# A fused transformer and expert kernel: two high parts of weights made earlier, other banks for normed tokens and one cross attention output, another order of ring slots, and the last two expert pairs reordered

### What is the reference?

```python
def second_block(x, mem, positions, ...):
    h = x
    for i in range(DEPTH):
        u = rms_norm_2(h, norm_mix[i])
        z, xbc, dt_raw, q_a, c_kv, k_rope, gate_ssd, gate_mla = split_cols(u @ w_in[i], IN_SPLITS)
        y_ssd = ssd_branch(z, xbc, dt_raw, ...) @ w_ssd_out[i]
        y_mla = mla_branch(q_a, c_kv, k_rope, positions, ...) @ w_mla_out[i]
        merged = jax.nn.sigmoid(gate_ssd) * y_ssd + jax.nn.sigmoid(gate_mla) * y_mla
        h = h + merged @ w_o[i]
        h = h + memory_cross_attention(rms_norm_2(h, norm_xattn[i]), rms_norm_2(mem, norm_mem[i]), w_xq[i], w_xkv[i], w_xo[i])
        h = h + hierarchical_moe(rms_norm_2(h, norm_moe[i]), w_router_group[i], b_router_group[i], ...)
    return rms_norm_2(h, norm_final)

def memory_cross_attention(h, mem, w_xq, w_xkv, w_xo):
    q = (h @ w_xq).reshape(b, s, XA_HEADS, XA_HEAD_DIM)          # 4 heads of 256
    k, v = jnp.split(mem @ w_xkv, 2, axis=-1)                    # each reshaped to 4 heads
    sc = jnp.einsum('bshd,bmhd->bhsm', q, k).astype(jnp.float32) * XA_HEAD_DIM ** -0.5
    pr = jax.nn.softmax(sc, axis=-1).astype(v.dtype)
    o = jnp.einsum('bhsm,bmhd->bshd', pr, v).reshape(b, s, XA_HEADS * XA_HEAD_DIM)
    return o @ w_xo

def hierarchical_moe(h, w_rg, b_rg, w_re, b_re, w_gate, w_up, w_down):
    ...                                                          # top 2 of 8 experts in one of 4 groups
    hg = jnp.einsum('td,edf->tef', t, w_gate)
    hu = jnp.einsum('td,edf->tef', t, w_up)
    act = jax.nn.silu(hg) * hu * combine[:, :, None]
    y = jnp.einsum('tef,efd->td', act, w_down)
```

### What does the change do?

Two calls of `hi_upto` make one more high part earlier, for `yb0` and for `ys0`. The four jobs that hold the transposed normed tokens (`h`) move from the product banks to banks 4 to 6 and bank 7; the output of the fourth head (`xO`, 3) moves from bank 7 to banks 4 to 6. The router's weights no longer get a high copy; the two ring slots that overlay the first high and low slots come ninth and tenth in the ring (counted from 0) and wait for an earlier unit. For the last two pairs, the sum of the pair before comes ahead of the transposition instead of behind it.

```diff
@@ -191,7 +191,6 @@
     G += [("y", 6), ("y", 7)]
     for n in ("wp0", "wp1", "xv0"):
         gemm(n)
-    G += [("h", j) for j in range(4)]
     for n in ("xk1", "xq0", "xq1", "xv1", "xo0", "xo1"):
         gemm(n)
 
@@ -223,8 +222,10 @@
         O += [("Y", i)]
     W += [("ys1", 0), ("ys1", 1)]
     ends[("ys1", 1)] = max(i for i, u in enumerate(units) if u[0] == "ys1")
-    W += [("xS", 0), ("xT", 0), ("xS", 1), ("xT", 1), ("xS", 2), ("xS", 3), ("xT", 2), ("xT", 3)]
-    O += [("xO", h) for h in range(4)]
+    W += [("h", 0), ("h", 1), ("h", 2)]
+    O += [("h", 3)]
+    W += [("xS", 0), ("xT", 0), ("xS", 1), ("xT", 1), ("xS", 2), ("xS", 3), ("xT", 2), ("xT", 3), ("xO", 3)]
+    O += [("xO", h) for h in range(3)]
     W += [("m", 0), ("m", 1), ("m", 2)]
     O += [("m", 3)]
     W += [("rtt", 0), ("ds", 0), ("cn", 0), ("od", 0), ("pT", 0), ("ws", 0)]
@@ -444,9 +445,11 @@
         assert a[0] <= early
         slots = [early + 8 * KB * i for i in range(5)]
         slots += [base + 80 * KB, base + 96 * KB]
-        slots += [base + 8 * KB * i for i in (1, 2, 0)]
+        slots += [base + 8 * KB * i for i in (1, 2)]
+        slots += [base + 8 * KB * i for i in (3, 6)]
+        slots += [base]
         slots += [base + 8 * KB * i for i in (4, 7, 5, 8)]
-        slots += [base + 8 * KB * i for i in (3, 6)] + [base + 72 * KB, base + 88 * KB]
+        slots += [base + 72 * KB, base + 88 * KB]
         ring = [at(f"ring{i}", o, [P, UW])[:, :] for i, o in enumerate(slots)]
 
 
@@ -533,12 +536,14 @@
                     sp.wait_ge(weights_used, UNIT["wp1"][-1] + 1)
                 if n == 5:
                     sp.wait_ge(weights_used, UNIT["xv1"][-1] + 1)
-                if 7 <= n < 10:
+                if n in (7, 8):
                     sp.wait_ge(lo_ready, NU - 9 + n)
-                if n == 10:
+                if n == 9:
+                    sp.wait_ge(weights_used, NU - 3)
+                if n == 11:
+                    sp.wait_ge(lo_ready, NU)
+                if n == 12:
                     sp.wait_ge(weights_used, NU - 1)
-                if n == 14:
-                    wait_full(sp, ("rtt", 0))
                 if n >= NRING:
                     held, which_part, _ = RING[n - NRING]
                     sp.wait_ge(sem(("first_used", "gu_full", "y_full")[which_part]), held + 1)
@@ -585,7 +590,8 @@
             for n in range(NU - 1):
                 lo(n, WIDTH[n] // 2 if n < NSHARE else WIDTH[n])
             pool.wait_ge(sem("sml_loaded"), 16)
-            pool.wait_ge(hi_ready, NU)
+            pool.wait_ge(raw_loaded[(NU - 1) % NRAW], 16 * ((NU - 1) // NRAW + 1))
+            pool.wait_ge(weights_used, NU - 3)
             pool.tensor_tensor(wr[:, :, :],
                                raw[:, (NU - 1) % NRAW, 0:288].rearrange("p (k e) -> p k e", e=36),
                                D("g_moe").unsqueeze(2).to_broadcast([P, 8, 36]), ALU.mult).then_inc(lo_ready, 1)
@@ -600,7 +606,7 @@
 
             def hi_upto(last):
 
-                while made[0] <= min(last, NU - 1):
+                while made[0] <= min(last, NU - 2):
                     n = made[0]
                     act.wait_ge(raw_loaded[n % NRAW], 16 * (n // NRAW + 1))
                     if n >= NSPL:
@@ -729,7 +735,7 @@
             act.dma_start(npost[:, :], npost_d).then_inc(sem("npost_loaded"), 16)
             for t in range(TT):
                 act.dma_start((mem0, mem1)[t][:, :], mem_d[:, t, :]).then_inc(sem("mem_loaded"), 16)
-            hi_upto(UNIT["ya0"][0] + 2)
+            hi_upto(UNIT["yb0"][1])
             hi_parts("or", 8, 0)
             act.wait_ge(sem("mem_loaded"), 32)
             for t in range(TT):
@@ -907,6 +913,7 @@
                     scan_unit(*unit)
                 if i in (3, 5, 7):
                     y_hi(i // 2 - 1)
+            hi_upto(UNIT["ys0"][2])
             y_square(7)
             hi_upto(UNIT["ys0"][2] + 2)
             y_hi(3)
@@ -2744,10 +2751,12 @@
                     code_rows()
                 if j + 2 - j % 2 < NT:
                     gather(j // 2 + 1, j % 2)
+                if j >= NT - 2:
+                    combine(j - 1)
                 act_transposed(j)
                 if j == 1:
                     residual_in()
-                if j:
+                if 0 < j < NT - 2:
                     combine(j - 1)
                 down(j)
                 if j == 0:
```

### What does the profiler show before the change?

One profiled execution on the slowest core, in us unless ns is written; L12 is line 12 of the kernel. 1 busy time (PEld: TensorE's weight loads), 2 busy tenths in 40 slices (PEclk: granted clock), 3 DMA queues, 4 the chain that ended last, 5 costly groups with the idle time before them and its releaser, 6 DMA issues.

```text
span 1013.7 us, 19307 instructions
## 1 busy us (share of the span) xinstructions
PE 968.4 (96%) x7747; PEld 800.9 (79%) x7748; DVE 569.0 (56%) x1381; ACT 427.8 (42%) x652; POOL 516.9 (51%) x403
## 2 busy tenths in 40 slices
PE   5999999999999999999999998999989999999985
PEld 4878989989989999999978898979977655555542
DVE  7886667676564746764339983331224755554542
ACT  5465345435455765655454544334433211112212
POOL 3657655465986977766677549888642000000000
PEclk9999999999999999999999999999999999999997
DMA  7656442344565644342443235669256999999993
GB/s 286 212 206 246 167 145 106 104 140 173 193 257 195 209 172 160 125 153 100 164 166 114 95 115 177 235 246 360 94 210 256 420 419 420 418 420 418 421 420 145
DMA packets 33060, 230.20 MB, mean 227 GB/s; under 512 B 3792, under 2 KB 3920, under 8 KB 5840
## 3 DMA queue, kind: packets, MB, share of 16 engines
q1 hardware_dynamic: 31248, 220.88, 57.1%
q10 hardware_dynamic: 1728, 8.13, 2.2%
HBM read 275.66 MB, written 3.67 MB: 276 GB/s over the span
## 4 chain that ended last, share of the span: by engine, by line
PE 79%; DVE 9%; DMA 3%; ACT 3%; POOL 3%; issue 2%; ACTq 0%; DVEq 0%; SPq 0%
PE ps L2084 9%; PE ps L2085 9%; PE ps L2086 9%; PE ps L2031 8%; PE ps L2033 8%; PE ps L2032 8%; PE ps L2707 8%; PE ps L2719 4%; PE ps L2646 3%; POOL wlo L582 3%; DMA ring<-in_experts 2%; PE ps L2735 2%; PE ps L2151 1%; ACT whi L609 1%; PE ps L2166 1%
## 5 line engine op out<-in xcount | busy, mean ns | idle before, releaser
L582 POOL TENSOR_TENSOR wlo<-raw,whi 128x512 fp32r<-128x512 f32 (+1 forms) x397 | 515.8, 1333 | 248.9 <-ACT whi L609 248.8
L2084 PE MATMUL ps<-xhi,whi 128*128 128x256 f32 x896 | 260.7, 291 | 6.2 <-POOL wlo L582 4.9
L609 ACT ACTIVATE whi<-raw 128x2048 fp32r<-128x2048 f32 (+4 forms) x112 | 207.6, 1856 | 134.6 <-PE ps L2033 63.2
L2085 PE MATMUL ps<-xhi,wlo 128*128 128x256 f32 x896 | 253.8, 283 | 0.0
L2086 PE MATMUL ps<-xlo,whi 128*128 128x256 f32 x896 | 253.7, 283 | 0.0
L2084 PEld LDWEIGHTS ps<-xhi,whi 128*128 128x128 f32 x896 | 172.1, 192 | 9.1 <-POOL wlo L582 5.6
L2085 PEld LDWEIGHTS ps<-xhi,wlo 128*128 128x128 f32 x896 | 172.2, 192 | 1.3 <-issue 1.0
L2086 PEld LDWEIGHTS ps<-xlo,whi 128*128 128x128 f32 x896 | 172.0, 192 | 0.0
L2031 PE MATMUL ps<-whi,xhi 128*128 128x512 f32 (+3 forms) x330 | 130.5, 396 | 3.1 <-DVE xlo L1102 2.4
L2033 PE MATMUL ps<-whi,xlo 128*128 128x512 f32 (+3 forms) x330 | 125.9, 382 | 0.0
L2032 PE MATMUL ps<-wlo,xhi 128*128 128x512 f32 (+3 forms) x330 | 125.7, 381 | 0.0
(11 more groups left out here) (474 smaller groups left out, 1356.3 us busy)
## 6 DMA issues: line engine op xcount, KB each, us to landing
ring<-in_experts SPq DMA_DIRECT2D x144, 1024.0 KB
raw<-in_weights SPq DMA_DIRECT2D x112, 1024.0 KB, 4.8
x<-in_x SPq DMA_DIRECT2D x2, 512.0 KB, 4.6
mem<-in_mem ACTq DMA_DIRECT2D x2, 512.0 KB, 8.7
mem_parts<-xhi ACTq DMA_DIRECT2D x1, 1024.0 KB, 4.5
mem_parts<-xlo ACTq DMA_DIRECT2D x1, 1024.0 KB, 8.0
xhi<-mem_parts ACTq DMA_DIRECT2D x1, 1024.0 KB, 4.9
xlo<-mem_parts ACTq DMA_DIRECT2D x1, 1024.0 KB, 11.4
```

The costliest lines, as they stand in the source:

```text
L582: ins = pool.tensor_tensor(wlo[:, j, c], raw[:, j, c], whi[:, j, c].bitcast(f32), ALU.subtract)
L609: act.activation(whi[:, n % NSPL, 0:w], raw[:, n % NRAW, 0:w], ACT.Copy).then_inc(hi_ready, 1)
L2084: mm(o_, wh[:, k, cc], hi[:, k0 + r0 + k, :], start=first, stop=False, skip_group_check=True)
L2085: mm(o_, wl[:, k, cc], hi[:, k0 + r0 + k, :], start=False, stop=False, skip_group_check=True)
```

### How long did it take before?

| what | before |
| --- | --- |
| median of three runs | 1019.09 us |
| the profiled execution's own time | 1017.23 us |
| its span | 1013.7 us |
| TensorE busy | 968.4 us (96%) |
| VectorE, ScalarE, GpSimd busy | 56%, 42%, 51% |
| mean granted clock of TensorE | 0.991 of full speed |
| moved by DMA | 230.20 MB, 227 GB/s on average |
| moved by DMA from 760, 770, 780 us, 10 us each | 239, 173, 424 GB/s |
| moved by DMA from 820 to 980 us | 419 to 420 GB/s |

### What happened to the run time?

Change in run time: -1.1%.

| what | before | after |
| --- | --- | --- |
| median of four runs each | 1017.94 us (1016.63 to 1021.56) | 1003.99 us (1002.95 to 1007.52) |
| ratio after / before | | 0.9889, 95% interval 0.9861 to 0.9916 |
| the profiled execution's own time, its span | 1017.23 us, 1013.7 us | 1007.52 us, 1005.4 us |
| mean granted clock, profiled execution | 0.991 | 0.991 |
| mean granted clock, the other executions of after | | 0.997, 0.996, 0.997 |

TensorE is busy for the same time, so what went is its idle time. By the ratio the change took off 11.3 us of 1017.94, with an interval from 8.6 to 14.1 us. The medians above differ by 14.0 us, but 23 executions of the kernel before, made later beside the experiments, had a median of 1015.5 us, which is 11.5 us above 1003.99: this text goes by the ratio.

The account below looks back on a forecast made before the run. TensorE, busy 96% of the span, was taken as the bound. Terms 1.7 + 2.7 + 1.3 + 2.5 + 2.1 + 0.3 = 10.6 us, lowered to 9.6 for smaller waits turning up, gave 1009.5 us, range 1004.5 to 1015.

Parts of the forecast that it names:

- The wait before `yb0`: Before `yb0`, TensorE's wait for GpSimd goes: 1.7 us.
- The wait before `ys0`: Before `ys0`, TensorE's wait for GpSimd, idle 3.97 us until it could start the low part, goes: 2.7 us.
- Normed tokens in banks of their own: After the normed tokens are transposed, TensorE's wait goes because `xk1` no longer shares their banks: 1.3 us.
- The wait in cross attention: In cross attention, a 2.9 us wait and some 2.3 us of slower matmuls go; of these 5.2 us, 2.5 are kept.
- the pessimistic case of the forecast: Clock drops again near 761 us, GpSimd late after `ys0`, early expert loads delay the last raw weights: 1020.5 us.
- So this wait goes: At the last expert pair's load, TensorE's 2.1 us wait goes; two earlier loads are worth 2.5 us each.
- Last pairs reordered: In the last two expert pairs, a wait for the gate is swapped against one for the transposed copy: 0.3 us.

### Why was the prediction right in its direction and cause, and wrong about the expert stream?

The forecast was 9.6 us less, which made 1009.5 us of the 1019.09 us of the kernel before. By the ratio of 0.9889 the change took 11.3 us off, which makes 1007.8 us of the same 1019.09; the median of 1003.99 us as measured is half a microsecond below the forecast range of 1004.5 to 1015. The main cause is that TensorE no longer waits for the low parts of the weights before `yb0` and `ys0`, the products of the retention and state space outputs. GpSimd makes a low part only once ScalarE has made the high part, and the change has ScalarE make those two earlier. With the two high parts made where they had been, and all else changed, the kernel took 1013.03 us at a ratio of 0.9970 to the kernel before. So 8.2 of the 11.3 us hang on those two lines, with an interval of 3.4 us either way.

Point by point, each with what the forecast gave it:

- **The wait before `yb0`, forecast 1.7 us.** The wait of 1.7 us is gone and the trace gained 2.1 us by 257 us. With this part alone taken back the kernel took 2.7 us more, and a square of ScalarE near 596 us came 2.8 us later in the trace. Right.
- **The wait before `ys0`, forecast 2.7 us.** The wait is gone and the trace gained 3.1 us. By subtraction of the two runs it is worth some 5.5 us, with a wide interval; with the difference of their clocks taken out (table below) 3.1 us are left. Right.
- **Normed tokens in banks of their own, forecast 1.3 us.** In the two traces 1.9 us were gained in that stretch, 1.3 us of it the wait; with their old banks alone put back, 1.5 us in the trace and 3.0 us by the ratio. Right.
- **The wait in cross attention, forecast 2.5 us: 2.9 us of waiting and 2.3 us of lower clock go, and 2.7 us come back as a smaller wait.** Mis-sized: 1.1 us in the profiled executions, and 2.1 us by the ratio when only the fourth output's bank was put back. The wait of 2.9 us went and one of 1.8 us for the next low part came, where 2.4 us had been expected. In the profiled execution half clock followed it just as it had followed the old one, and the sum had counted that as gone; only the pessimistic case of the forecast had it return. It costs 1.7 us by the rows below, (0.40 + 0.45) x 2 us before, and not 2.3. The stretches around it, before and then after:

```profile
752.00:754.00 2.00, 0.18 (x1) 0.00 (x0) 0.00 (x0) 2.00 (x2) 0.17 (x1) 1.00 0.98 414
754.00:756.00 2.00, 0.89 (x4) 0.84 (x5) 0.69 (x1) 0.24 (x1) 2.00 (x2) 1.00 1.05 446
756.00:758.00 2.00, 2.00 (x7) 1.57 (x7) 0.00 (x0) 0.35 (x1) 2.00 (x3) 0.60 0.98 414
758.00:760.00 2.00, 2.00 (x7) 1.57 (x6) 0.69 (x1) 2.00 (x2) 0.79 (x1) 0.55 0.44 139
```

```profile
756.00:758.00 2.00, 0.36 (x2) 0.00 (x0) 0.69 (x1) 0.00 (x0) 2.00 (x2) 1.00 0.65 270
758.00:760.00 2.00, 1.86 (x6) 1.51 (x7) 0.00 (x0) 0.00 (x0) 0.71 (x2) 0.72 0.43 74
760.00:762.00 2.00, 2.00 (x7) 1.52 (x6) 0.00 (x0) 0.00 (x0) 0.00 (x0) 0.50 0.93 393
```

  (Columns: us, then busy time and instructions of PE, PEld, DVE, ACT and POOL, then the granted clock, the DMA share and GB/s. Where PE is busy for 0.18 or 0.36 of 2 us, the rest is the wait.) Its root is neither bank nor GpSimd: the raw weights stood in SyncE's list behind an expert load that waits for the end of the product `xv1`, and ScalarE waited 6.21 us for them before it could make the high part. With the two expert loads put behind them the wait and the half clock were gone and the kernel took 1001.13 us. It was so in the kernel before too (6.23 us), whose two low parts the forecast had read as made back to back: there the second started at 760.12 us, 1.33 us after the first had ended. After the change they are back to back, from 748.06 to 758.08 us.
- **"So this wait goes", forecast 2.1 us at the last pair's load.** This is the step that failed. The wait is 2.0 us. Two reasons hold together. The expert weights stream through a ring of 18 slots, and TensorE's progress itself frees them, so a gain upstream moves loads and matmuls alike; with both high parts late, and the kernel 8.2 us dearer, this wait was 2.7 us and no shorter. And the two loads started early bought no lasting lead, since all slots were full by 784 us, before the first expert step freed one (174 and 295 GB/s for 4 us each). With the old order of slots put back the kernel took 0.4 us more, and the wait was 2.6 us. The stage gained 0.95 us in all. The chain of waits at the last pair, before (start, us, what) and after:

```profile
963.73 24.22 DMA ring<-in_experts
...
988.08 3.29 PE ps L2707 x32
991.37 3.06 PE ps L2615 x6
994.43 1.91 PE ps L2707 x32
```

```profile
956.88 23.25 DMA ring<-in_experts
...
980.27 3.21 PE ps L2714 x32
983.49 3.13 PE ps L2622 x6
986.62 1.86 PE ps L2714 x32
988.48 1.13 PE ps L2742 x4
989.61 0.28 PE ps L2698 x2
```

  (Lines 2615 and 2622 hold the same matmuls of a constant, whose result is not used. Both kernels issue them to keep TensorE busy, here between the two halves of the gate and up products, and they count as busy time.)
- **Last pairs reordered, forecast 0.3 us.** In the second chain the sum of the pair before (line 2742) stands straight behind the last gate matmuls and ahead of the transposition (2698), inside the time in which the gate is computed. From the last gate matmuls (994.43 and 986.62 us) to the first scaled copy of their result (1000.63 and 992.34 us) it is 6.20 us before and 5.72 after: 0.5 us. The exchange that was forecast is there: the kernel before waits for the gate, as the line below has it, and this wait is gone, while those for the transposed copy `aT` grew from 0.8 to 1.8 us. This rests on the traces; it was not undone alone.

```profile
PE ps L2691 <- DVE ac L1904: 1.9, 2, 1.0
```

That the two traces differ by 9.6 us without their different starts, which is the forecast to the tenth, is luck: cross attention and the expert stream gave 1.4 and 1.2 us less than forecast, the other terms 1.5 us more, and the forecast had taken 1.0 us off its sum of 10.6 without a row for it.

**What the forecast did not have.** It counted waits at one clock. In the profiled executions the clock fell three times ahead of the tail, both before and after (near 302, 756 and 988 us, and near 300, 758 and 980 us), for 1.7 us each, so the 9.6 us between them hold no clock. Executions of the kernel before with the same mean granted clock are 8 to 10 us longer than those after: at 0.991 spans of 1013.7, 1014.2 and 1014.5 us against 1005.4, at 0.996 five spans from 1009.8 to 1011.4 us against 1001.7. Among the 23 executions of before that were made beside the experiments 0.001 of mean clock goes with 0.80 us. With this the spans of all runs can be put at the clock of the changed kernel, an estimate that is good to about 1 us:

| kernel | mean span, mean clock | dearer than the changed kernel, by the ratio | at equal clock | forecast |
| --- | --- | --- | --- | --- |
| changed kernel | 1002.5 us, 0.9952 | | | |
| before, 23 executions | 1013.3 us, 0.9925 | 11.3 us | 8.6 us | 9.6 us |
| both high parts late | 1010.6 us, 0.9909 | 8.2 us | 4.7 us | 4.4 us |
| that for `yb0` alone late | 1005.4 us, 0.9936 | 2.7 us | 1.6 us | 1.7 us |
| normed tokens in their old banks | 1004.1 us, 0.9945 | 3.0 us | 1.0 us | 1.3 us |
| fourth output in its old bank | 1005.6 us, 0.9935 | 2.1 us | 1.7 us | 2.5 us |
| ring slots and router's weights as before | 1004.1 us, 0.9932 | 0.4 us | 0.0 us | 2.1 us |
| two expert loads behind the raw weights | 999.7 us, 0.9950 | 4.7 us less | 3.0 us less | |

At equal clock the waits cost their length and little else, and the parts add up: 4.7 + 1.0 + 1.7 + 0.0 us, with the 0.5 us of the reordering, make 7.9 of the 8.6 us. The rest of the 11.3 us is clock, some 2 us for the difference of 0.9925 and 0.9952. That fewer waits are the reason for the higher clock fits the run with both high parts late, whose ten executions had 0.991 on average, but four executions of after are few, and the other parts of the change may share in it.

The Trainium skill, in "DMA: Bandwidth & Descriptors" (Specifications), gives 435 GB/s as the ceiling of the 16 ports into the core's memory. The 418 to 421 GB/s at which the expert stream runs here from 829 to 980 us lie just below it. The same table gives some 358 GB/s as the limit of one core at the chip's main memory (HBM), which this trace exceeds; here the measurement decides. That within that stage only fewer bytes, or a queue that never runs dry, would help is argued from this; no run here tests it.

### What carries over to other kernels?

Where an engine makes operands ahead for a busy TensorE, look for the call that stands behind an unrelated wait in program order, on the queue of the loads too. Moving it was free here as far as the runs show, and each removed wait was worth about its length, and more where half clock had followed it. Where a ring of loads is released by the consumer, earlier loads helped here only until the ring was full; count the slots before pricing them at the bandwidth. Price a removed wait only up to the next operand that then comes late.

### What did the runs show of the hardware?

Several waits of TensorE of under 3 us were followed by half clock, 1.2 instead of 2.4 GHz, for about 3.4 us, which costs 1.7 us. It was so behind 2.9, 1.8 and 2.0 us of waiting near 755, 757 and 979 us, but not surely. The same wait of 1.9 us near 300 us was followed by it in the traces of before and after and not in that of the kernel with the old order of slots:

```profile
302.00:304.00 2.00, 2.00 (x11) 2.00 (x10) 1.23 (x4) 2.00 (x6) 2.00 (x3) 0.50 0.91 385
```

```profile
302.00:304.00 2.00, 2.00 (x19) 2.00 (x18) 2.00 (x6) 2.00 (x6) 1.35 (x2) 1.00 0.58 242
```

(The changed kernel first: 11 matmuls in 2 us, the other 19.) The wait of 1.8 us near 757 us was followed by it in the changed kernel and not in the kernel with the normed tokens in their old banks, nor in the one with the high part for `yb0` alone late. In the former it ends at 756.76 us, and the clock stays full, with 10 matmuls in 2 us:

```profile
758.00:760.00 2.00, 2.00 (x10) 1.66 (x9) 0.19 (x1) 0.00 (x0) 0.00 (x0) 1.00 0.84 315
```

And 1.7 us near 248 us brought none in the profiled execution of before but did in both kernels that put this wait back. Executions of one kernel differ accordingly: 23 of the kernel before had mean clocks from 0.989 to 0.996 and times from 1011.89 to 1019.79 us. So what a wait costs by the clock can't be read from one trace.
